# The down weights of an expert as one 2 MB transfer, and every second pair of gate and up columns

### What does this kernel compute?

```python
hg = jnp.einsum('td,edf->tef', t, w_gate[e])      # w_gate[e]: 1024 x 512, 2 MB
hu = jnp.einsum('td,edf->tef', t, w_up[e])        # w_up[e]:   1024 x 512, 2 MB
h = jax.nn.silu(hg) * hu * gates[:, g, :, None]
y = y + jnp.einsum('tef,efd->td', h, w_down[e])   # w_down[e]: 512 x 1024, 2 MB
```

### What was edited?

Down is loaded with four neighbouring rows of the matrix on a partition (row 4p + c in column block c), 16 KB in one piece, by one transfer of 2 MB in the place of two of 1 MB. Experts 2 and 31 still take theirs in two halves. To match, the two matmuls of a step of gate and up no longer take the first and the last 256 columns, but the column pairs 0, 1 of every four and the pairs 2, 3. The bytes, the matmuls and their sizes stay the same in number.

```diff
-            down_v = w_down[0].rearrange("e (h p r) d -> p e h (r d)", p=P, r=2)
+            down_v = w_down[0].rearrange("e (p r) d -> p e (r d)", p=P)
...
-            def load_down(e, s, landed=None, second=None):
-                for half in range(2):
-                    sp.dma_start(wd[s][:, 2 * half:2 * half + 2, :].rearrange("p (o c) d -> p o (c d)", o=1),
-                                 down_v[:, bass.ds(e, 1), half, :]
-                                 ).then_inc(second if second and half else landed or wd_in[s], 16)
+            def load_down(e, s, landed=None):
+                sp.dma_start(wd[s][:].rearrange("p (o c) d -> p o (c d)", o=1),
+                             down_v[:, bass.ds(e, 1), :]).then_inc(landed or wd_in[s], 16)
+
+            def load_down_half(e, s, half, landed=None):
+                c = slice(half * (F // P // 2), (half + 1) * (F // P // 2))
+                sp.dma_start(wd[s][:, c, :].rearrange("p (o c) d -> p o (c d)", o=1),
+                             down_v[:, bass.ds(e, 1), c.start * D:c.stop * D]).then_inc(landed or wd_in[s], 16)
...
-                load_down(SEQ_OF[n], s, second=wd_last if n == NE - 1 else None)
+                if n == NE - 1:
+                    load_down_half(SEQ_OF[n], s, 0)
+                    load_down_half(SEQ_OF[n], s, 1, landed=wd_last)
+                else:
+                    load_down(SEQ_OF[n], s)
...
+                    fours = w1[s][:, :, k, :].rearrange("p a (q h i) -> p a q h i", h=2, i=2)
                     for h in range(2):
-                        last = mm(ps[64 * h:64 * h + 64, 1, :], lhs, w1[s][:, :, k, h * (F // 2):(h + 1) * (F // 2)],
-                                  start=(k == 0), stop=(k == KD - 1))
+                        last = mm(ps[64 * h:64 * h + 64, 1, :], lhs, fours[:, :, :, h, :], start=(k == 0), stop=(k == KD - 1))
...
-                    down(main, n, s, wd_in[s], need, onto=n == NSUM)
+                    down(main, n, s, wd_in[s], down_need, onto=n == NSUM)
```

More of the change, by code:

```diff
@@ L589, in store_hn2 @@
                 sp.dma_start(hn2_v[j * P:j * P + TOK[j], :], rows).then_inc(hn2_out[2 if j == NT - 1 else j % 2], 16)
-            def load_down_half(e, s, half):
-                sp.dma_start(wd[s][:, 2 * half:2 * half + 2, :].rearrange("p (o c) d -> p o (c d)", o=1),
-                             down_v[:, bass.ds(e, 1), half, :]).then_inc(wd_in[s], 16)
             store_hn2(0)
@@ L1848, in turn @@
                 s, need = n % NSLOT, 32 * (n // NSLOT + 1)
+                down_need = 16 * (n // NSLOT + 1 + (s == SPARE))
                 def last_turn(k):
@@ L1890, in turn @@
                 if n == NE - 1:
-                    down(main, n, s, wd_in[s], need - 16, last_half=wd_last, onto=True)
+                    down(main, n, s, wd_in[s], down_need, last_half=wd_last, onto=True)
                     fold_rows(1)
                 else:
-                    down(main, n, s, wd_in[s], need, onto=n == NSUM)
+                    down(main, n, s, wd_in[s], down_need, onto=n == NSUM)
                 if n in PICK_TURNS:
@@ L1916, in block_past @@
                 transpose_act(spill, b)
-                down(spill, b, SPARE, wd_past, 32 * b + 32)
+                down(spill, b, SPARE, wd_past, 16 * b + 16)
                 pe.wait_ge(spill["lo_ready"], b + 1)
```

### Where does the old version spend its time?

The page is one execution under the profiler, slowest core; times in us unless marked ns, Lnnn a source line. Parts: engine busy times, 40 slices in busy tenths (PEclk is TensorE's granted clock), DMA queues, the critical chain, the costliest instruction groups (busy, mean ns, idle before and its releaser), DMA issues.

```text
span 687.6 us, 8928 instructions
## 1 busy us (share of the span) xinstructions
PE 662.0 (96%) x3773; PEld 365.8 (53%) x3773; DVE 293.4 (43%) x574; ACT 128.3 (19%) x226; POOL 51.2 (7%) x52
## 2 busy tenths in 40 slices
PE   7999999999998999999999999999999999999993
PEld 4999999887862443444434434344343434433341
DVE  5636228631156743335423443354333324433371
ACT  6422244211561001000100010000100000010071
POOL 2000000000001110001000010001000000100112
PEclk9999999999999999999999999999999999999998
DMA  9950600068459999999999999999999999999992
GB/s 286 341 156 2 244 2 1 1 274 342 181 164 390 402 423 418 419 420 418 420 417 421 419 419 418 419 420 419 418 420 418 422 418 418 421 418 420 423 407 88
DMA packets 46059, 229.47 MB, mean 334 GB/s; under 512 B 8242, under 2 KB 15435, under 8 KB 21955
## 3 DMA queue, kind: packets, MB, share of 16 engines
q1 hardware_dynamic: 43219, 224.00, 81.1%
q0 software_dynamic: 2800, 4.90, 1.9%
HBM read 227.26 MB, written 5.90 MB: 339 GB/s over the span
## 4 chain that ended last, share of the span: by engine, by line
PE 62%; SPq 26%; DMA 6%; DVE 2%; issue 1%; ACT 1%; POOL 0%; POOLq 0%; DVEq 0%
SPq L556 17%; PE ps L1775 17%; PE ps L1585 13%; PE ps L1799 9%; SPq L562 9%; PE ps L1657 8%; PE ps L1832 6%; DMA w<-in_moe_w_up 4%; DMA out<-x_sb 1%; PE ps L1684 1%; PE ps L1788 1%; DVE hexT L1412 1%; PE ps L1738 1%; PE ps L1549 1%; PE ps L1551 1%
## 5 line engine op out<-in xcount | busy, mean ns | idle before, releaser
L1775 PE MATMUL ps<-w,xT 128*64 128x512 f32 x1024 | 226.5, 593 | 2.5 <-DVE xT L987 1.7
L1775 PEld LDWEIGHTS ps<-w,xT 128*64 128x64 f32 x1024 | 72.6, 137 | 147.8 <-issue 142.6
L987 DVE TENSOR_TENSOR x_sb<-ps,x_sb 128x512 f32<-128x512 f32 (+1 forms) x160 | 103.0, 682 | 54.1 <-PE ps L1657 41.9
L1799 PE MATMUL ps<-wd,hexT 128*64 128x512 f32 x512 | 116.9, 599 | 3.3 <-DVE hexT L1412 1.0
L987 DVE TENSOR_TENSOR hexp<-silu_g,ps 128x256 f32<-128x256 f32 x30 | 12.6, 421 | 177.7 <-ACT silu_g L908 177.7
L671 POOL DMA_INDIRECT xg<-hn_rows,idx x31 | 35.8, 1153 | 463.1 <-PE ps L1765 359.1
L1799 PEld LDWEIGHTS ps<-wd,hexT 128*64 128x64 f32 x512 | 33.9, 136 | 66.2 <-issue 54.9
L1832 PE MATMUL ps<-y_hi,home 64*128 64x512 f32 x300 | 62.7, 412 | 0.0
L1832 PE MATMUL ps<-y_lo,home 64*128 64x512 f32 x300 | 59.5, 390 | 0.0
L916 ACT ACTIVATE y_hi<-ps,gate_of 128x512 fp32r<-128x512 f32 x30 | 20.6, 687 | 205.4 <-PE ps L1799 194.1
L1585 PE MATMUL ps<-hT_hi,wi_hi 128*128 128x288 f32 x224 | 48.7, 299 | 0.0
(11 more groups left out here) (249 smaller groups left out, 621.7 us busy)
## 6 DMA issues: line engine op xcount, KB each, us to landing
wd<-in_moe_w_down SPq DMA_DIRECT2D x64, 1024.0 KB, 23.7
w<-in_moe_w_gate SPq DMA_DIRECT2D x62, 1024.0 KB, 25.0
w<-in_moe_w_up SPq DMA_DIRECT2D x62, 1024.0 KB, 26.5
wo<-in_w_out SPq DMA_DIRECT2D x2, 2048.0 KB, 10.9
x_sb<-in_x_prompt SPq DMA_DIRECT2D x4, 512.0 KB, 8.5
hn_rows<-hn2p SPq DMA_DIRECT2D x4, 512.0 KB, 3.7
w<-in_moe_w_gate SPq DMA_DIRECT2D x4, 512.0 KB, 13.9
w<-in_moe_w_up SPq DMA_DIRECT2D x4, 512.0 KB, 14.6
```

Source lines behind the costliest of these rows:

```text
L987: return nc.vector.tensor_tensor(out, a, b, op)
L1775: last = mm(ps[64 * h:64 * h + 64, 1, :], lhs, w1[s][:, :, k, h * (F // 2):(h + 1) * (F // 2)], start=(k == 0), stop=(k == KD - 1))
L1799: last = mm(ps[64 * h:64 * h + 64, 3, :], lhs, wd[s][:, c, h * 512:(h + 1) * 512], start=(c == 0 and not onto), stop=(c == F // P - 1))
```

### What were the times without the change?

| what | value |
|---|---|
| median of 3 runs | 690.35 us |
| the profiled execution: its own time, its span | 689.45 us, 687.6 us |
| TensorE (PE) busy | 662.0 us, 96% of the span |
| VectorE (DVE) busy | 293.4 us, 43% |
| bytes moved by DMA | 229.47 MB, mean 334 GB/s |
| gate and up product, line 1775 | 226.5 us busy, 1024 matmuls |
| down product, line 1799 | 116.9 us busy, 512 matmuls |

### Did it help?

The kernel now needs 1.1% more time.

The changed kernel takes 697.7 us (median of 4 runs, 697.43 to 698.8) against 690.68 us for the kernel before in the same comparison (4 runs, 689.75 to 691.85). The ratio is 1.0108, with a 95% interval of 1.0094 to 1.0121: the kernel became about 7 us slower.

What follows compares the result with a forecast made beforehand. The prediction took TensorE's matmul chain in the expert stage as the bound, transfers just ahead. Joins saving 1.5 us of transfer time and matmuls costing nothing extra gave 0 to 1 us off 690.35 us: 689.7 us, range 686.5 to 692.5 us.

Steps and rivals of the forecast that it cites:

- TensorE's own chain of matmuls sets the end, with the transfers just ahead of it.: Expert stage: TensorE, busy 357.93 of 360 us, bounds the end; transfers have a head start of up to three experts.
- The matmuls stay the same in number and size.: Matmuls of the expert stage: the change leaves their number and size as before, with no cost put on them.
- The sum is 0 to 1 us off 690.35 us.: Whole kernel: the expected saving is 0 to 1 us, taken off a time before of 690.35 us.
- The way to the slower side: Gate and up read in pairs with 8-byte gaps: 495 ns on each of 1024 matmuls, about 1197 us; 5 in 100.
- a pair still uses two neighbours of each read: Gate and up reads: the reason given for holding the full 495 ns or a fraction at only 5 in 100.
- two hits in each give full bandwidth: Gate and up reads: by the skill's rule for 16-byte lines, the pairs cost nothing.
- A guess of 0.05 us of queue time for each join: DMA queue, expert stage: joining pairs removes about 30 transfers, saving 1.5 us of transfer time; no row carries the guess.
- the visible wait of 0.7 us: TensorE's only wait for weights after 600 us; the end could gain this and perhaps some stalls too short to show.

### Why was the prediction wrong?

The prediction said 689.7 us and no change worth measuring; the time went from 690.68 to 697.7 us. The main cause is the new order in which the gate and up matmuls read their columns. Each now uses two of every four neighbouring float32, half of each 16 bytes, and takes 230 ns in the place of 220 ns (time of a turn's 32, divided by 32): 7.37 us for the 32 of a turn instead of 7.04 us. With the columns put back alone (256 neighbouring ones, the large transfer kept) the kernel took 688.37 us, and with the two smaller transfers put back alone (the new columns kept) it took 697.47 us, beside 690.99 us for the kernel before on the same chip.

- **"TensorE's own chain of matmuls sets the end, with the transfers just ahead of it."** Right on the side that mattered: 0.33 us more in each of 32 turns, 10.6 us in all, went to the end for the most part. It was not so clean before. Two neighbouring turns of TensorE took 14.43 and 13.54 us, 14.0 on the mean, while the 6.29 MB of a turn took 15.0 us at 419 GB/s: the transfers were the slower side in a plain turn, and their head start was used up only near the end (in the changed kernel the turns take 14.75 and 13.84 us). So the chain that ended last had, before, 32% of its length in issues of transfers and transfers, and TensorE waited for weights in the turns that began at 616.30 and 631.71 us. By the turns of the same kind before them (14.45 and 13.54 us) these two took 15.41 and 13.79 us, that is 0.96 and 0.25 us more. A slower TensorE hides such waits.
- **"The matmuls stay the same in number and size. The sum is 0 to 1 us off 690.35 us."** This is the step that failed. Number, shape and, in the expert stage from 240 to 600 us, the granted clock (1.00) stayed, but not the rate at which the operand is read. The price was left at zero, and was 10 ns on each of 1024 matmuls.
- **The way to the slower side, priced at 495 ns a matmul and held for 5 in 100.** Its direction was right and its size 50 times too large. The 495 ns are a difference of durations (1097 and 602 ns), and durations overlap. In time passed, the 8 matmuls that read one float32 of every eight, so one in each 16 bytes that they touch, took 3.92 us, and the first 8 of gate and up, with runs of 256, 1.94 us: 248 ns more each.

```profile
204.57 3.92 PE L1738 MATMUL ps<-x_sb,pick 128*64 128x512 f32 x8
214.79 1.94 PE L1775 MATMUL ps<-w,xT 128*64 128x512 f32 x8 [0.85 <-DVE xT L987]
```

The clock is no reason for that: the granted clock was 0.69 from 204.5 to 208.5 us there, and with the columns put back the same 8 took 3.87 us at 1.00. Two of four is another case, and "a pair still uses two neighbours of each read" was taken for free. It was not: reading all four costs nothing, even with gaps of 16 bytes between (688.57 us), and reading two of the four costs 5%, whether they are neighbours or not (697.7 and 697.46 us). What was not parted is whether the 5% are for the half-used 16 bytes or for their being shared: the two matmuls of a step run side by side, and in both slow orders they read the two halves of the same 16 bytes. The Trainium skill, "SBUF — State Buffer", section "Door 1: The DMA port swizzle", states that lines are 16 bytes and that two hits in each give full bandwidth. The size of 16 bytes agrees with these runs; that two hits suffice does not for this read, by 220 against 230 ns, and the measurement decides. The same sentence goes on that each access that crosses to a new line pays a penalty, which the prediction left out; the slow orders do cross to a new line twice as often.
- **A guess of 0.05 us of queue time for each join, 1.5 us in all, of which the end can get the visible wait of 0.7 us.** The queue had 38,899 packets after 43,219 (4,320 fewer) and moved 421 GB/s after 419 in the full stretch. At those rates the 6.29 MB of a turn take 14.94 us in the place of 15.01, 0.07 us less, or 2.1 us over 30 turns. As the rates are rounded to 1 GB/s, that is good to a factor of about two; the guess was of the right size. With contiguous columns the end got 2.6 us, more than the 0.7 us allowed. With the pairs in place it got nothing (697.7 us with the large transfer, 697.47 us without), since there no wait of TensorE for a transfer is left to shorten.

The sum, from medians: the larger transfer gives 2.6 us when the columns are contiguous, and the pairs cost 697.7 - 688.4 = 9.3 us on top of it. These two times are from two comparisons, in which the kernel before differed by 0.3 us; within one, every second column against contiguous ones, both with the large transfer, cost 697.46 - 688.37 = 9.1 us. The 10.6 us of matmul time less about 1.2 us of waits that vanish are 9.4 us; that these agree so well is partly luck, as single profiled executions differ from their medians by a microsecond. One such difference can be named. In the profiled execution after, the stretch 214.4 to 219 us had a granted clock of 0.63, part of it at 1.2 GHz in the place of 2.4 GHz, and the first eight matmuls of gate and up took 3.61 us in the place of 1.94. With the pairs kept and two transfers, the same stretch was granted 1.00 and the eight took 2.02 us, and the median was the same. The profiled execution with the dip took 698.8 us, the other three of the changed kernel 697.43 to 697.75 us. So that dip is no part of the 7 us.

What stays open is the exact way of the 2.6 us. The profiled executions of the kernel before and of the one with contiguous columns and the large transfer both wait 0.7 us for the same up weights, and differ by 0.4 us only (689.45 and 689.04 us); the medians differ by more. The higher rate is seen, its path to the end is argued.

### What carries over to other kernels?

Count the 16-byte groups that a float32 moving operand touches, not its elements. Here whole groups with gaps of 16 bytes between them were free, half-used groups (read by two matmuls side by side) cost 5% of the matmul, and groups used for one element about doubled it. If a layout of one operand has to be matched by a stride in another, try runs of four, starting at every fourth column as here, and look at which of the two is read on the engine that sets the end. The kernels with runs of four and of 256 columns and the large transfer (688.57 and 688.37 us) give up the match between the columns and the rows of down, so they do the work but not the layer's sum; no run has both the gain and the right sum. Where two engines are nearly level, as here at 358 of 360 us and a DMA share of 1.01, faster transfers give little (2.6 us here, and nothing once TensorE was slower), while a loss of 10 ns on a matmul of TensorE is paid a thousand times.

### What did the runs show of the hardware that was not expected?

- A moving operand read at two of every four float32 costs 230 ns for 512 columns in the place of 220 ns, the same for neighbours (0, 1 of 4) as for every second one. Runs of four with gaps of four cost 220 ns, the same as two runs of 256. That a half-used group is the reason, and not its use by both matmuls of a step, is not shown.
- A read of one float32 in eight took nearly the same time at a granted clock of 0.69 (3.92 us for 8 matmuls) as at 1.00 (3.87 us).
- Joined transfers of 2 MB with pieces of 16 KB, for a third of the bytes, raised a full queue from 419 to 421 GB/s, 0.5%; no run parts the size of the transfer from that of the pieces. Each join of two 1 MB transfers saved 144 packets: 4,320 over 30.
